# The last output stage: two of the four sums of weight blocks of a pair formed by adding DMAs from Pool

## The edit

A tile `added` is laid over rows of `act_lo` that the last stage no longer reads. For pairs 1 to 5 Pool loads block 10 into its first half and then issues a second DMA that adds block 11 to it in place; in the same way it forms 00+10 in the second half. VectorE's adds for these two sums are left for pair 0 only, and so is the wait for them. VectorE's add for 10+11+00 reads the first half, and waits until the adding DMA has landed. The sync queue no longer loads block 10 for pairs 1 to 5. The order of Pool's list in a pair: the plain load of 10; the two subtractions of the corner; the adding DMA of 11; the plain load of 00; the addition of the corner; the adding DMA of 10.

```diff
@@ -161,6 +161,8 @@
 
 
         act_hi = sb("act_hi", [P, KT, S], F32R)
+        with ExitStack() as early:
+            added = sb("added", [P, KT, S], F32, early)
         act_lo = sb("act_lo", [P, KT, S], F32R)
         with ExitStack() as early:
             y_lows = sb("y_lows", [P, KT, S], F32R, early)
@@ -283,6 +285,7 @@
         fourth.close()
         block_sums = (mkv[:, 0, :, :].rearrange("p h m -> p (h m)"), mkv[:, 1, :, :].rearrange("p h m -> p (h m)"))
         x_rows = (x_even[:, :, :], wk[:, 2:4, :])
+        added_rows = tuple(added[:, 4 * n:4 * n + 4, S // 2:S] for n in range(2))
 
         ps_p = ctx.enter_context(nc.psum_tensor("ps_p", [P, 2, S], F32))
         ps_s = ctx.enter_context(nc.psum_tensor("ps_s", [P, 2, S], F32))
@@ -300,7 +303,7 @@
         first_hi = sem("first_hi")
         first_split = sem("first_split")
         quad_done = sem("quad_done")
-        s_x = [sem(f"s_x{n}") for n in range(4)]
+        s_x = [None, sem("s_x1"), sem("s_x2"), sem("s_x3")]
         s_raw = [sem("s_raw0"), sem("s_raw1")]
         s_ada = [sem("s_ada0"), sem("s_ada1")]
         s_stage = [sem("s_stage0"), sem("s_stage1")]
@@ -442,7 +445,9 @@
         own = {n: sem(f"own_{n}") for n in ("act", "dve", "pool")}
 
         s_block = [sem(f"s_block{n}") for n in range(4)]
-        block_sum = Count(sem("block_sum"), fast=4)
+        block_sum = Count(sem("block_sum"), fast=2)
+        s_long_sum, s_short_sum = sem("s_long_sum"), sem("s_short_sum")
+        first_block_sum = sem("first_block_sum")
         block_hi = Count(sem("block_hi"), fast=7)
         block_split = Count(sem("block_split"), fast=7)
         product_done = Count(sem("product_done"), fast=7)
@@ -514,8 +519,14 @@
         def raw_block(f, k):
             return raw[:, slot("fast", f), k * BLOCK:(k + 1) * BLOCK]
 
-        FAST_FROM = (block_sums[1], raw_block(0, 0), block_sums[0], block_sums[0], raw_block(0, 1), block_sums[1],
-                     raw_block(1, 1))
+        def fast_from(p, n):
+            if p and n in (2, 3):
+                return added_rows[n - 2]
+            return (block_sums[1], raw_block(0, 0), block_sums[0], block_sums[0], raw_block(0, 1), block_sums[1],
+                    raw_block(1, 1))[n]
+
+        def as_from(p, n, ap):
+            return ap.rearrange("p (a n) -> p a n", a=4) if p and n in (2, 3) else ap
         FIRST_SUM, SECOND_SUM = ps_s[:, 0, 0:TOKENS], ps_t[:, 0, 0:TOKENS]
         LONG_SUM = (ps_s[:, 1, 0:TOKENS], ps_t[:, 1, 0:TOKENS])
         EARLY_TOKENS, LATE_TOKENS = slice(0, TOKENS), slice(TOKENS, S)
@@ -682,10 +693,10 @@
                     store_tile(PLAIN - 1, 0)
                 sp.wait_ge(block_split.sem, block_split.at("fast", p, 4))
                 load_block(p + 1, 1, 1)
-                sp.wait_ge(block_sum.sem, block_sum.at("fast", p, 3))
-                load_block(p + 1, 1, 0)
+                if p == 0:
+                    sp.wait_ge(first_block_sum, 2)
                 load_block(p + 1, 0, 0)
-                sp.wait_ge(block_sum.sem, block_sum.at("fast", p, 4))
+                sp.wait_ge(block_sum.sem, block_sum.at("fast", p, 2))
                 sp.wait_ge(block_split.sem, block_split.at("fast", p, 6))
                 load_block(p + 1, 0, 1)
                 if p == 0:
@@ -1693,10 +1704,15 @@
                         act.wait_ge(s_block[2 * f + k], 16 * p)
                     else:
                         act.wait_ge(s_raw[slot("fast", f)], 16 * (half("fast", 0, f) + 1))
+                elif n in (2, 3):
+                    if p:
+                        act.wait_ge((s_long_sum, s_short_sum)[n - 2], 32 * p)
+                    else:
+                        act.wait_ge(first_block_sum, n - 1)
                 else:
-                    act.wait_ge(block_sum.sem, block_sum.at("fast", p, (2, None, 1, 3, None, 4)[n]))
+                    act.wait_ge(block_sum.sem, block_sum.at("fast", p, (1, None, None, None, None, 2)[n]))
                 fast_slot_free(act, p, n)
-                fn(fast_slot(n, w_hi), FAST_FROM[n], ACT.Copy).then_inc(block_hi.sem, 1)
+                fn(as_from(p, n, fast_slot(n, w_hi)), fast_from(p, n), ACT.Copy).then_inc(block_hi.sem, 1)
 
             def copy_corner(p):
                 act.wait_ge(product_done.sem, product_done.at("fast", p, 2))
@@ -2525,25 +2541,23 @@
 
             def first_sums(p, n):
                 if n == 0:
-                    if p:
-                        dve.wait_ge(s_block[2], 16 * p)
-                        dve.wait_ge(s_block[3], 16 * p)
-                        dve.wait_ge(block_split.sem, block_split.at("fast", p - 1, 5))
-                    else:
-                        for f in range(2):
-                            dve.wait_ge(s_raw[slot("fast", f)], 16 * (half("fast", 0, f) + 1))
-                    tt(block_sums[0], raw_block(1, 0), raw_block(1, 1), ALU.add).then_inc(block_sum.sem, 1)
+                    for f in range(2):
+                        dve.wait_ge(s_raw[slot("fast", f)], 16 * (half("fast", 0, f) + 1))
+                    tt(block_sums[0], raw_block(1, 0), raw_block(1, 1), ALU.add).then_inc(first_block_sum, 1)
+                elif p:
+                    dve.wait_ge(s_block[0], 16 * p)
+                    dve.wait_ge(block_split.sem, block_split.at("fast", p - 1, 7))
+                    dve.wait_ge(s_long_sum, 32 * p)
+                    tt(block_sums[1].rearrange("p (a n) -> p a n", a=4), added_rows[0],
+                       raw_block(0, 0).rearrange("p (a n) -> p a n", a=4), ALU.add).then_inc(block_sum.sem, 1)
                 else:
-                    if p:
-                        dve.wait_ge(s_block[0], 16 * p)
-                        dve.wait_ge(block_split.sem, block_split.at("fast", p - 1, 7))
-                    dve.wait_ge(block_sum.sem, block_sum.at("fast", p, 1))
+                    dve.wait_ge(first_block_sum, 1)
                     tt(block_sums[1], block_sums[0], raw_block(0, 0), ALU.add).then_inc(block_sum.sem, 1)
 
             def last_sums(p, n):
                 if n == 2:
                     dve.wait_ge(block_split.sem, block_split.at("fast", p, 3))
-                    tt(block_sums[0], raw_block(0, 0), raw_block(1, 0), ALU.add).then_inc(block_sum.sem, 1)
+                    tt(block_sums[0], raw_block(0, 0), raw_block(1, 0), ALU.add).then_inc(first_block_sum, 1)
                 else:
                     if p:
                         dve.wait_ge(s_block[1], 16 * p)
@@ -2552,8 +2566,8 @@
 
             def block_low(p, n):
                 dve.wait_ge(block_hi.sem, block_hi.at("fast", p, (1, 2, 3, 5, 6, 7, 4)[n]))
-                tt(fast_slot(n, w_lo), FAST_FROM[n], fast_slot(n, w_hi).bitcast(F32), ALU.subtract).then_inc(
-                    block_split.sem, 1)
+                tt(as_from(p, n, fast_slot(n, w_lo)), fast_from(p, n), as_from(p, n, fast_slot(n, w_hi).bitcast(F32)),
+                   ALU.subtract).then_inc(block_split.sem, 1)
 
             def scale_x(p):
                 i = p + PLAIN
@@ -2606,7 +2620,8 @@
             for p in range(NFAST):
                 if p:
                     read_bank(p - 1, 5)
-                last_sums(p, 2)
+                if p == 0:
+                    last_sums(p, 2)
                 block_low(p, 6)
                 if p:
                     scale_x(p)
@@ -2619,7 +2634,6 @@
                 if p == 0:
                     out2(PLAIN - 1, 1)
                 if p < NFAST - 1:
-                    first_sums(p + 1, 0)
                     first_sums(p + 1, 1)
                 read_bank(p, 2)
                 if p < NFAST - 1:
@@ -2703,15 +2717,36 @@
             loop(pool, "hg", hg, order=o)
             pool.wait_ge(level_in.sem, level_in.at("hg", 7, NLEV - 1))
 
+            def from_block(p, f, k):
+                return wt[TILE0["fast"] + 2 * p + f][:, k * BLOCK:(k + 1) * BLOCK].rearrange("p (a n) -> p a n", a=4)
+
             for p in range(NFAST):
                 x = x_rows[(p + PLAIN) % 2]
+                more = p + 1 < NFAST
+                if more:
+                    if p == 0:
+                        pool.wait_ge(proj_done, tile_no("out2", PLAIN - 1, 1) + 2)
+                    else:
+                        pool.wait_ge(block_split.sem, block_split.at("fast", p, 3))
+                    pool.dma_start(added_rows[0], from_block(p + 1, 1, 0)).then_inc(s_long_sum, 16)
                 pool.wait_ge(x_scaled, 2 * p + 2)
                 pool.wait_ge(corner_copied.sem, corner_copied.at("fast", p, 1))
                 tt(x[:, 1, LATE_TOKENS], x[:, 1, LATE_TOKENS], corner[:, 1, :], ALU.subtract).then_inc(corner_added.sem, 1)
                 tt(x[:, 1, EARLY_TOKENS], x[:, 1, EARLY_TOKENS], corner[:, 1, :], ALU.subtract).then_inc(
                     corner_added.sem, 1)
+                if more:
+                    pool.wait_ge(s_long_sum, 32 * p + 16)
+                    pool.dma_start(added_rows[0], from_block(p + 1, 1, 1), accum_op=ALU.add).then_inc(s_long_sum, 16)
+                    if p:
```

(7 more changed lines are left out.)

## The computation

```python
def second_block(x, c, norm_g, w_ada, b_ada, w_in, ..., w_out):
    ...
        y = jnp.concatenate([att, hg], axis=-1) @ w_out[l]
        x = x + gate[:, None, :] * y
    return x
```

## The kernel as it stood

| what | us |
|---|---|
| median of 3 runs (lowest to highest) | 1859.9 (1859.87 to 1860.23) |
| span of the profiled execution | 1857.9 |
| TensorE matmuls busy | 1851.6 |
| VectorE busy | 1285.2 |
| ScalarE busy | 830.6 |
| Pool busy | 210.6 |

### Profiler output for the unedited kernel

The page is one execution under the profiler, slowest core; times in us unless marked ns, Lnnn a source line. Parts: engine busy times, 40 slices in busy tenths (PEclk is TensorE's granted clock), DMA queues, the critical chain, the costliest instruction groups (busy, mean ns, idle before and its releaser), DMA issues.

```text
span 1857.9 us, 26478 instructions
## 1 busy us (share of the span) xinstructions
PE 1851.6 (100%) x9142; PEld 1553.5 (84%) x9142; DVE 1285.2 (69%) x1847; ACT 830.6 (45%) x1227; POOL 210.6 (11%) x203
## 2 busy tenths in 40 slices
PE   9999999999999999999999999999999999999999
PEld 8888888888888887887788888888888888888999
DVE  6766678888888877667844444455566666659986
ACT  6543433333333373233644444444555455557333
POOL 3500000000000003443000000000222222111111
PEclk9999999999999999999999999999999999999999
DMA  7344145444444435765222222221212212223442
GB/s 285 113 151 189 68 159 181 172 160 165 178 160 160 179 114 196 247 239 201 87 83 93 93 92 72 93 93 68 85 74 90 90 68 90 79 80 127 150 155 92
DMA packets 52002, 244.85 MB, mean 132 GB/s; under 512 B 5864, under 2 KB 7400, under 8 KB 32624
## 3 DMA queue, kind: packets, MB, share of 16 engines
q1 hardware_dynamic: 51504, 241.02, 36.7%
q10 hardware_dynamic: 448, 3.17, 0.4%
HBM read 235.75 MB, written 8.41 MB: 131 GB/s over the span
## 4 chain that ended last, share of the span: by engine, by line
PE 94%; DVE 4%; issue 1%; ACT 1%; POOLq 0%; DVEq 0%; another core or an unknown queue 0%; ACTq 0%
PE ps_p L729 25%; PE ps_p L731 25%; PE ps_p L730 25%; PE ps_o L894 1%; PE ps_s L1090 1%; PE ps_t L1188 1%; PE ps_t L1189 1%; PE ps_t L1187 1%; PE ps_t L878 1%; PE ps_s L1188 1%; PE ps_s L1187 1%; PE ps_s L1189 1%; PE ps_x L748 1%; DVE act_lo L2238 1%; PE ps_s L868 0%
## 5 line engine op out<-in xcount | busy, mean ns | idle before, releaser
L729 PE MATMUL ps_p<-act_hi,w_hi 128*128 128x512 f32 x2080 | 832.6, 400 | 0.3 <-DVE w_lo L1739 0.3
L731 PE MATMUL ps_p<-act_hi,w_lo 128*128 128x512 f32 x2080 | 812.0, 390 | 0.0
L730 PE MATMUL ps_p<-act_lo,w_hi 128*128 128x512 f32 x2080 | 810.6, 390 | 0.0
L731 PEld LDWEIGHTS ps_p<-act_hi,w_lo 128*128 128x128 f32 x2080 | 390.4, 188 | 85.2
L729 PEld LDWEIGHTS ps_p<-act_hi,w_hi 128*128 128x128 f32 x2080 | 391.0, 188 | 75.2 <-issue 1.2
L730 PEld LDWEIGHTS ps_p<-act_lo,w_hi 128*128 128x128 f32 x2080 | 391.4, 188 | 73.4 <-issue 0.7
L1211 ACT ACTIVATE w_hi<-raw 128x2048 fp32r<-128x2048 f32 x141 | 269.5, 1912 | 270.1 <-PE ps_p L731 251.4
L1734 DVE TENSOR_TENSOR w_lo<-raw,w_hi 128x2048 fp32r<-128x2048 f32 x139 | 318.7, 2293 | 72.2 <-ACT w_hi L1211 60.5
L2029 DVE CUSTOM_DVE_ANT_0 mkv<-mkv,c_all 128x1024 f32<-128x1024 f32 x96 | 146.0, 1557 | 3.3 <-DVE wk L1776 2.9
L2677 POOL TENSOR_TENSOR ssq_a<-ssq_a,wk 128x512 f32<-128x512 f32 x15 | 36.3, 2420 | 724.8 <-ACT wk L1475 724.8
L2697 POOL TENSOR_TENSOR hz<-hqk,hd 128x128 f32<-128x128 f32 x48 | 34.2, 713 | 728.6 <-DVEq L2403 690.0
(11 more groups left out here) (435 smaller groups left out, 2578.5 us busy)
## 6 DMA issues: line engine op xcount, KB each, us to landing
raw<-wt_dram SPq DMA_DIRECT2D x146, 1024.0 KB, 4.8
mkv<-ada_dram SPq DMA_DIRECT2D x96, 512.0 KB, 4.4
raw<-wt_dram SPq DMA_DIRECT2D x20, 512.0 KB, 4.8
qkv<-xT_dram SPq DMA_DIRECT2D x16, 256.0 KB, 2.9
spill_dram<-Y SPq DMA_DIRECT2D x16, 256.0 KB, 2.2
out_dram<-wk SPq DMA_DIRECT2D x15, 256.0 KB, 2.1
Y<-xT_dram SPq DMA_DIRECT2D x3, 1024.0 KB, 10.7
mem_raw<-memT_dram SPq DMA_DIRECT2D x4, 512.0 KB, 11.9
```

The costliest lines, as they stand in the source:

```text
L729: mm(o, wh, hi[:, k, 0:n], start=at == 0, stop=False)
L730: mm(o, wh, lo[:, k, 0:n], start=False, stop=False)
L731: last = mm(o, wl, hi[:, k, 0:n], start=False, stop=at == KT - 1)
```

## Forecast, written ahead of the run

The prediction took TensorE to bound the last stage. No stall in steady pairs, 1 to 3 us more in the first two handovers, less up to 1 us gained, made +2 us: 1862.0 us, range 1858.8 to 1872.0.

## Timing with the edit

Run time went up by 0.86%.

The changed kernel takes 1876.86 us (median of 4, 1872.9 to 1877.5), against 1860.07 us before (four runs): a ratio of 1.0086, 95% interval 1.0072 to 1.0101. It is slower by 16.8 us. The profiled execution is the shortest of the four: 1872.9 us, span 1871.1 us, 13.2 us more than the span before.

The account below looks back on a forecast made before the run.

Parts of the forecast that it names:

- What bounds the stage: Last stage: TensorE has no gap from the second pair on, with VectorE below it at 8.6 to 8.8 of 10 us.
- VectorE's freed time: Two adds fewer on VectorE per handover: a gain of at most about 1.2 us, once, and nothing elsewhere.
- The new path: Each handover: Pool issues the adding transfer after two corner subtractions; VectorE's add and the bank read wait for its landing.
- The size of the transfer: Pool's adding transfer: estimated 6 to 7 us, against 4.8 us for a plain load of the same 512 KB.
- The time that it was given: Steady pairs: the transfer must land within 7.3 us, so no stall; in pair 1 some 4.7 us remain.
- The first handover: First two handovers together: 1 to 3 us more, less up to 1 us gained.
- The other end: Transfer of 10 us or more: five handovers stall some 3 us or more each, 1875 us; no separate chance given.
- a likeliest case of +2 us: Whole kernel: no steady stall, early handovers' loss less the gain, +2 us; the outcome "same" had chance 0.55.

## Afterwards

### Why the prediction was wrong

**What bounds the stage, and what VectorE's freed time is worth: right.** TensorE bounded the last stage, and the prediction gave the two adds fewer on VectorE at most 1.2 us. No run takes the adds away alone, but after the change VectorE was not short of time: it was busy for 2.85 of 10 us in a window in which TensorE stood still for 2.06 us.

**The new path: right.** The prediction saw that the adding transfer can be issued only behind Pool's corner subtractions and that VectorE's add, and the bank read behind it, wait for it to land. That is what happened, and it is the main cause of the loss of 16.8 us (1876.86 us against 1860.07 us): VectorE waited 25.6 us in five pairs for that transfer, and TensorE stood still for 9.5 us in five gaps. With only this sum (block 10 plus block 11) given back to VectorE the kernel took 1860.85 us; with the other sum (00+10) given back instead it took 1882.02 us.

**The size of the transfer: the step that failed first.** The prediction put the adding transfer at "6 to 7 us" from issue to landing; it took 7.6 us (median, 6.3 to 8.0). The adding is the price: with a second transfer that overwrites in place of adding, by the same queue at the same place, the landing came after 4.8 us, and the kernel took 1863.4 us. The estimate took the plain load's 4.8 us of the undisturbed kernel and put 1 to 2 us on top, where adding cost 2.8 us.

**The time that it was given: the step that failed with it.** In the steady pairs, the third handover and later, the transfer was given 7.3 us from its issue to the last landing that delays nothing. That was read off a handover of the kernel before, in which Pool's two subtractions took 1.45 us. After the change they took 2.8 us at that handover (1.14 and 1.73 us), beside VectorE's work, and at the two other steady handovers Pool also waited 0.5 and 0.8 us for the plain load to land. 7.3 - 1.4 is 5.9 us for a transfer of 7.7 us, a stall of 1.8 us, and the trace has 1.82 us at that handover. With each gap taken off the time from issue to VectorE's add, the three steady handovers had 5.0, 5.9 and 5.4 us of room, so even a transfer of 6 to 7 us would have stalled each of them, by 0.1 to 2 us. They were put down with no stall and had 1.46, 1.82 and 2.06 us. In the second handover it was the reverse: the prediction left "some 4.7 us" there, from a pair in which the subtractions had been slow before (3.40 and 0.74 us); after the change they took 1.45 us, there were 7.3 us of room, and the stall was 0.82 us.

**The first handover: too small, with one cause missing.** The prediction gave the first two handovers 1 to 3 us more together, less up to 1 us gained. Their gaps were 3.35 and 0.82 us, 3.9 us more than the 0.28 us before, and a fall of the clock came on top. Beside the late sum there is a cause that the prediction didn't look for: the store of an earlier output tile, which the bank read must wait for, landed after 5.1 us in place of 2.0 us, in a window in which the DMA engines were 0.89 busy (0.54 before). With the bank read moved ahead of the add, VectorE still waited 4.9 us for that store, and TensorE 3.4 us. The prediction treated the new transfers only as an own path; the other transfers became slower beside them too (the sync queue's plain loads took 7.1 us, from 4.8 us).

**The clock was not in the sum.** After the gap of 3.35 us and again after the last handover's (2.06 us in the window) the granted clock was 0.61 and 0.60 over some 4.4 us, mostly the lower of the two levels; each cost 1.6 us. After the three gaps between, of 0.82, 1.46 and 1.82 us, it stayed at 1.00. The length of the gap alone does not decide it: with the sum 10+11 started a pair ahead in a second buffer (1865.3 us), a gap of 1.75 us was followed by 0.61 over 4.4 us. The profiled execution had a mean clock of 0.998, the other three of the changed kernel 0.996 to 0.997, and they are 3.7 to 4.6 us longer; that more such stretches make up that difference is likely, but they have no trace.

**The other end was named, for the wrong size.** The rival of the prediction, "a transfer that takes 10 us or more" with five stalls of some 3 us, gave 1875 us, nearly the measured 1876.86 us. That the numbers meet is in part luck: the transfer took 7.6 us, and what stood in for the long stalls was the smaller room (gaps of 0.8 to 3.4 us, 9.5 us together) and 3.1 us of clock. With the landing put at 6 to 7 us beside a limit of 7.3 us, little was left for error, and a stall in the steady pairs comes three times; that should have weighed more than a likeliest case of +2 us.

What no run isolated: whether reading the destination or the smaller packets (528 in place of 144 for 512 KB) make an adding transfer slow, why the adding transfer took 9.9 us when the other sum was VectorE's again, and how the 16.8 us divide between landing and clock in the executions without a trace.

### What to carry to other kernels

Work taken off an engine that has slack buys nothing, and a transfer put in its place turns a wait of zero into a whole chain of issue, transfer and landing: measure that chain against the room which the handover leaves, with the engines as slow as they will be beside each other, not as fast as they were. An adding transfer costs clearly more than a plain load of the same bytes (7.6 us against 4.8 us here), so issue it a stage ahead with a second buffer (1865.3 us here in place of 1876.9 us, still 5.2 us more than with VectorE's sums), and look at which stores and loads it will delay. Where an engine's list is in order, ask what stands behind the new wait.

### What the runs showed of the hardware

Transfers of one queue slow those of another: with Pool's transfers added a store of 256 KB from the sync queue took 5.1 us in place of 2.0 us. The Trainium skill (DMA: Bandwidth & Descriptors, "Issuing engines are not separate DMA queues") says that transfers of all issuing engines run on the same 16 DMA engines and interleave. The trace agrees: the store of 5.1 us went while both queues moved data, the one of 2.0 us had only the sync queue's beside it.

An adding transfer lands later than a plain one of the same 512 KB (7.6 us against 4.8 us) and moves in 528 packets in place of 144. Its issue is recorded with 1.29 us on Pool, a plain one with 0.77 us where no adding one was about; yet Pool's next instruction began 0.79 us after the start of the one (1811.91 to 1812.70) and 0.76 us after that of the other, so the longer row did not hold Pool longer.

VectorE's and Pool's instructions are longer beside each other: the same subtraction on Pool took 0.72 to 1.73 us in the changed kernel and up to 3.40 us before, and an add on VectorE that takes 1.22 us alone took 3.44 us, in the kernel that starts the sum 10+11 a pair ahead, while Pool worked through three DMA issues and two subtractions.
